# Attention steps in pairs on TensorE, four tiles of the head moved into the stream, and squares on VectorE

**Profiler page.** The page is one execution under the profiler, slowest core; times in us unless marked ns, Lnnn a source line. Parts: engine busy times, 40 slices in busy tenths (PEclk is TensorE's granted clock), DMA queues, the critical chain, the costliest instruction groups (busy, mean ns, idle before and its releaser), DMA issues.

```text
span 3227.2 us, 50271 instructions; the slowest of 8 cores (3219.4 to 3227.2 us)
## 1 busy us (share of the span) xinstructions
PE 2984.1 (92%) x16919; PEld 1289.7 (40%) x17216; DVE 1413.7 (44%) x2190; ACT 1767.8 (55%) x2267; POOL 157.4 (5%) x274
## 2 busy tenths in 40 slices
PE   2988999999998999999998899999999889999998
PEld 0333344444443344444443234444444333344443
DVE  0655344442265534453155544444316554445422
ACT  2687883431277887243048788524206878833321
POOL 0001000000000100000000000000000000000000
PEclk9998999999999999999999899999999989999999
DMA  8452263434372325434436234343334532334332
GB/s 173 107 85 43 66 107 69 85 69 79 67 145 51 61 66 96 77 72 81 78 89 110 47 78 90 67 91 67 72 72 109 89 51 66 58 63 82 76 70 77
DMA packets 77203, 258.38 MB, mean 80 GB/s; under 512 B 17568, under 2 KB 27424, under 8 KB 58016
## 3 DMA queue, kind: packets, MB, share of 16 engines
q0 software_dynamic: 47968, 207.18, 36.7%
q1 hardware_dynamic: 28992, 47.97, 4.2%
HBM read 420.33 MB, written 41.94 MB: 143 GB/s over the span
## 4 chain that ended last, share of the span: by engine, by line
PE 81%; issue 6%; DVE 5%; ACT 5%; DMA 1%; SPq 1%; ACTq 0%; DVEq 0%; another core or an unknown queue 0%
PE psall L839 14%; PE psall L826 12%; PE psall L688 11%; PE psall L776 10%; PE psall L647 7%; PE psall L746 6%; PE psall L786 5%; PE psall L810 3%; PE psall L582 3%; PE psall L694 2%; PE psall L642 2%; PE psall L757 2%; ACT pring L952 2%; PE psall L535 1%; SPq L1510 1%
## 5 line engine op out<-in xcount | busy, mean ns | idle before, releaser
L952 ACT ACTIVATE pring<-psall,sm_s 128x1024 bf16<-128x1024 f32 x864 | 941.7, 1113 | 146.9 <-PE psall L647 140.9
L688 PE MATMUL psall<-pring,arena 128*128 128x256 bf16 (+1 forms) x2500 | 506.8, 317 | 38.8 <-ACT rs L971 7.7
L826 PE MATMUL psall<-hT_s,wring 128*128 128x512 bf16 x2008 | 452.4, 384 | 16.3 <-ACT hT_s L891 13.8
L839 PE MATMUL psall<-arena,wring 128*128 128x512 bf16 x2008 | 450.4, 379 | 2.1
L776 PE MATMUL psall<-hT_s,wring 128*128 128x512 bf16 x1504 | 359.9, 379 | 8.4 <-ACT rf L1040 6.8
L874 ACT ACTIVATE sqb<-xT_s 128x512 bf16<-128x512 f32 x144 | 89.8, 626 | 498.3 <-DVE xT_s L1364 443.9
L647 PE MATMUL psall<-arena 64*128 64x256 bf16 (+1 forms) x2560 | 343.2, 320 | 5.1 <-ACT pring L952 4.7
L1040 ACT ACTIVATE rf<-psall,sm_s 128x512 f32<-128x512 f32 x192 | 131.5, 687 | 349.0 <-PE psall L776 349.0
L688 PEld LDWEIGHTS psall<-pring,arena 128*128 128x128 bf16 x2560 | 226.6, 99 | 212.3 <-issue 94.0
L826 PEld LDWEIGHTS psall<-hT_s,wring 128*128 128x128 bf16 x2048 | 202.2, 99 | 264.5 <-issue 30.1
L1377 DVE TENSOR_TENSOR arena<-rf 128x512 bf16<-128x512 f32 x256 | 176.5, 692 | 275.6 <-ACT rf L1058 275.6
(11 more groups left out here) (117 smaller groups left out, 2615.8 us busy)
## 6 DMA issues: line engine op xcount, KB each, us to landing
wring<-w_ff POOLq DMA_DIRECT2D x64, 1024.0 KB, 8.2
wring<-w_mod POOLq DMA_DIRECT2D x48, 1024.0 KB, 12.8
wring<-w_gb POOLq DMA_DIRECT2D x48, 768.0 KB, 6.8
wring<-w_qkv POOLq DMA_DIRECT2D x28, 1024.0 KB, 8.3
nv<-stage SPq DMA_DIRECT2D x72, 256.0 KB, 2.3
nkT<-stage SPq DMA_DIRECT2D x72, 256.0 KB, 2.3
wring<-w_o POOLq DMA_DIRECT2D x8, 1024.0 KB, 8.2
nf<-rbx POOLq DMA_DIRECT2D x16, 448.0 KB, 6.6
```

The lines of the kernel that those rows point to most:

```text
L688: mm = pe.matmul(ps[:, 4 + x, q0:q0 + n], v, pring[:, i % NP, x, o:o + n], start=st.first, stop=stop)
L826: mm = pe.matmul(bank(("F", l, j, h)), wv[:, k, j % 4 * 128:(j % 4 + 1) * 128], hT[:, k, h * 512:(h + 1) * 512], start=k == 0, stop=k == 7)
L839: mm = pe.matmul(bank(("E", l, c, h)), wv[:, j, :], arena[:, j * 1024 + h * 512:j * 1024 + (h + 1) * 512], start=j == 0, stop=j == 31)
L952: act.activation(out=pring[:, i % NP, :, :], in_=ps[:, 2 * (i % 2):2 * (i % 2) + 2, :], func=AF.Exp, bias=smc("mb", st.col), scale=0.125). ...
```

**Old kernel.**

| what | value |
|---|---|
| time of the kernel, two runs | 3233.44 and 3476.13 us, median 3354.79 |
| time of the profiled execution | 3228.26 us |
| span of the profile, slowest core | 3227.2 us |
| TensorE matmul busy | 2984.1 us (92%) |
| weight loads | 1289.7 us (40%) |
| ScalarE busy | 1767.8 us (55%) |
| VectorE busy | 1413.7 us (44%) |
| chain that ended last, TensorE's share | 81% |
| exponentials of the scores | x864, mean 1113 ns |

**Task.**

```python
for l in range(DEPTH):                                     # 4
    h = rmsnorm(xs, g_norm1[l]) * (1.0 + ms[1]) + ms[0]
    qa, ka, va, qb, kb, vb, qc, kc, vc, gates = project(h, w_in[l], b_gate[l])
    qa = apply_axial_rope(qa, rope)
    ka = apply_axial_rope(ka, rope)
    qb = apply_axial_rope(rmsnorm(qb, g_qnorm[l]), rope)
    kb = apply_axial_rope(rmsnorm(kb, g_knorm[l]), rope)
    oa = diff_attention(qa, concat(ka, cache_a_k), concat(va, cache_a_v), lam, ...)  # two softmaxes, subtracted
    ob = gqa_attention(qb, concat(kb, cache_b_k), concat(vb, cache_b_v))
    oc = neighbourhood_attention(qc, kc, vc, cache_c_k, cache_c_v, rel_bias[l])
    xs = xs + ms[2] * merge(oa, ob, oc, gates, w_branch_a[l], w_branch_b[l], w_branch_c[l], w_out[l])
    h2 = rmsnorm(xs, g_norm2[l]) * (1.0 + ms[4]) + ms[3]
    xs = xs + ms[5] * sq_relu_mlp(h2, w_ff1[l], w_ff2[l])
```

**Change tried.** In the parts of A and B the stream now goes by cycles of two steps: two steps' scores, then values of earlier steps with the modulation fill between them, then the other fills, then A's sums for the cycle's steps. C keeps one step a cycle. The tiles k and q of j = 2 and 3, second half, leave A's head and become fills of the stream, with VectorE doing their evictions and the copy of k. All ten tiles of B are filled in by units of five cycles, and C's projections begin one cycle after A's scores end. The squares of B's tiles move from ScalarE to VectorE.

```diff
+LATE_TILES = [("A", "k", 2, 1), ("A", "q", 2, 1), ("A", "k", 3, 1), ("A", "q", 3, 1)]
+
+
 def head_order():
 
     out = []
-    for h in range(2):
-        tiles = [("P", "A", d, j, h) for d in ("qk" if h == 0 else "kq") for j in range(4)]
-        for i in range(4):
-            out += tiles[2 * i:2 * i + 2]
-            if h == 0:
-                out.append(("V", "A", i))
-            elif i % 3 == 0:
-                out.append(("V", "A", 4 + i // 3))
-            if i == (3 if h == 0 else 1):
-                out.append(("V", "B", h))
+    tiles = [("P", "A", d, j, 0) for d in "qk" for j in range(4)]
+    for i in range(4):
+        out += tiles[2 * i:2 * i + 2] + [("V", "A", i)]
+    out += [("V", "B", 0), ("P", "A", "k", 0, 1), ("P", "A", "k", 1, 1), ("V", "A", 4), ("V", "B", 1),
+            ("P", "A", "q", 0, 1), ("P", "A", "q", 1, 1), ("V", "A", 5)]
...
+CYCLES = [(n, n + 1) for n in range(0, NA + NB, 2)] + [(n,) for n in range(NA + NB, NS)]
+NCY = len(CYCLES)
+CA, CB = NA // 2, (NA + NB) // 2
+VALUES_AT = (1, 2, 2, 3, 3, 4, 4, 4, 5, 5)
...
+    plan = [[] for _ in range(NCY + 8)]
     for i, st in enumerate(STEPS):
-        plan[i + LAG + (1 if st.first else 0)].append(i)
+        if st.mix == "C":
+            plan[CB + i - NA - NB + LAG + (1 if st.first else 0)].append(i)
+        else:
+            plan[i // 10 * 5 + VALUES_AT[i % 10]].append(i)
     return plan
...
+ROOM = ((3, 3, 5, 5, 4), (6, 8, 6, 6, 4))
+
 
 def fill_plan(last):
 
-    plan = [[] for _ in range(NS + 8)]
-    due = [(DONE_AT[("A", g)] + 6, g) for g in range(8)]
+
+    plan = [[] for _ in range(NCY + 8)]
     mods = [(0, b) for b in range(4, 12)] + ([] if last else [(1, b) for b in range(4)])
-    thirds = ((0, 3), (3, 6), (6, 8))
     for i, t in enumerate(V_LATE):
-        plan[i].append(Fill("V", ("A", t), 0, 8, 5 - i))
-    for i, name in enumerate([("B", "k", 0, 0), ("B", "k", 0, 1)] + [("B", "q", j, h) for j in range(2) for h in range(2)]):
-        n = 2 + 12 * i
-        for m, (k0, k1) in enumerate(thirds):
-            plan[n + m].append(Fill("P", name, k0, k1, 7))
-        plan[n + 4].append(Fill("R", name, 0, 0, 7))
-        plan[n + 6].append(Fill("Q", name, 0, 0, 7))
-        plan[n + 9].append(Fill("M", mods.pop(0), 0, 0, 7))
-    n = NA + LAG
-    vs = [("V", ("C", t)) for t in range(8)]
-    for i, name in enumerate([("B", "q", j, h) for j in (2, 3) for h in range(2)]):
-        kind, other = vs.pop(0)
-        for m, (k0, k1) in enumerate(thirds):
-            plan[n + m].append(Fill("P", name, k0, k1, 7))
-            plan[n + 3 + m].append(Fill(kind, other, k0, k1, 6))
-        plan[n + 4].append(Fill("R", name, 0, 0, 7))
-        plan[n + 5].append(Fill("Q", name, 0, 0, 7))
-        n += 7
-    for at, g in due:
-        while plan[at]:
-            at += 1
-        plan[at].append(Fill("S", (g,), 0, 0, 7))
-    use = 0
-    cs = vs + [("P", ("C", d, j, h)) for j in range(4) for d in "kq" for h in range(2)]
+        plan[0].append(Fill("V", ("A", t), 0, 8, 5 - i))
+    tiles = LATE_TILES + [("B", "k", 0, 0), ("B", "k", 0, 1)] + [("B", "q", j, h) for j in range(4) for h in range(2)]
+    for u, name in enumerate(tiles):
+        n = 5 * u
+        if u:
+            plan[n].append(Fill("P", name, 0, 3, 7))
+        plan[n + 1].append(Fill("P", name, 3 if u else 0, 8, 7))
+        if u < 8:
+            plan[n + 2].append(Fill("M", mods.pop(0), 0, 0, 7))
+        plan[n + 2].append(Fill("R", name, 0, 0, 7))
+        if name[0] == "B":
+            plan[n + 3].append(Fill("Q", name, 0, 0, 7))
+    for g in range(8):
+        plan[DONE_AT[("A", g)] + 4].append(Fill("S", (g,), 0, 0, 7))
+    cs = [("V", ("C", t)) for t in range(8)] + [("P", ("C", d, j, h)) for j in range(4) for d in "kq" for h in range(2)]
+    both = 5 * len(tiles)
+    bank, n, k, room = 6, CA + 1, 0, 0
     for kind, name in cs:
-        for k0, k1 in thirds:
-            plan[n].append(Fill(kind, name, k0, k1, (6, 7)[use % 2]))
-            n += 1
-        use += 1
-    n += 2
+        while k < 8:
+            room = room or (3 if n >= CB else ROOM[n >= both][n % 5])
+            k1 = min(8, k + room)
+            plan[n].append(Fill(kind, name, k, k1, bank))
+            room -= k1 - k
+            k = k1
+            if not room:
+                n += 1
+        k = 0
+        if n >= both:
+            bank = 13 - bank
+        elif room:
+            n, room = n + 1, 0
+    n = max(n + 2, CB + 4)
     while mods:
-        plan[n].append(Fill("M", mods.pop(0), 0, 0, (6, 7)[use % 2]))
-        use += 1
+        plan[n].append(Fill("M", mods.pop(0), 0, 0, bank))
+        bank = 13 - bank
         n += 6
-    assert n < NS + 8
+    assert n < NCY + 8
...
-        seen = {("kv", l, "B")}
+        seen = {("kv", l, "B"), ("q", l, "A"), ("k", l, "A")}
...
+        def pe_sums(pe, l, which):
 
             for i in which:
                 st = STEPS[i]
-                mix, g = st.mix, st.g
-                pe.wait_ge(EXP.sem, EXP.at(l, i))
-                if st.mask is not None:
-                    pe.wait_ge(PRM.sem, PRM.at(l, i))
                 if st.first:
-                    if g:
-                        pe.wait_ge(RAW.sem, RAW.at(l, mix, g - 1))
-                        pe.wait_ge(LND.sem, LND.at("den", l, mix, g - 1))
-                    elif mix != "A":
-                        pe.wait_ge(RAW.sem, RAW.at(l, "A" if mix == "B" else "B", 7))
-                        pe.wait_ge(LND.sem, LND.at("den", l, "A" if mix == "B" else "B", 7))
-                    else:
-                        pe.wait_ge(EVD.sem, EVD.at("V", l, "A", 7))
-                        pe.wait_ge(LND.sem, LND.at("N", l, 0, 0))
...
+        def pe_cycle_values(pe, l, which):
+
+            for i in which:
+                pe_values(pe, l, i, which if i == which[-1] and STEPS[i].mix != "A" else ())
+            if which and STEPS[which[0]].mix == "A":
+                pe_sums(pe, l, which)
+
         def pe_stream(pe, l):
-            for n in range(NS):
-                pe_scores(pe, l, n)
+
+
+            for n in range(NCY):
+                for i in CYCLES[n]:
+                    pe_scores(pe, l, i)
+                which = VALUES[n]
+                if n >= CB or len(which) < 2:
+                    for f in FILLS[l][n]:
+                        pe_fill(pe, l, f)
+                    pe_cycle_values(pe, l, which)
+                    continue
+                pe_values(pe, l, which[0], ())
                 for f in FILLS[l][n]:
-                    pe_fill(pe, l, f)
-                if VALUES[n]:
-                    pe_values(pe, l, VALUES[n])
+                    if f.kind == "M":
+                        pe_fill(pe, l, f)
+                sums = STEPS[which[0]].mix == "A"
+                for i in which[1:]:
+                    pe_values(pe, l, i, which if i == which[-1] and not sums else ())
+                for f in FILLS[l][n]:
+                    if f.kind != "M":
+                        pe_fill(pe, l, f)
+                if sums:
+                    pe_sums(pe, l, which)
...
-            if f.kind == "P" and f.name[0] == "B" and f.k1 == 8:
-                act.wait_ge(EVD.sem, EVD.at("P", l, *f.name))
-                act.activation(out=sqb[:, f.name[3] % 2, :], in_=rf[:, 0, :], func=AF.Square).then_inc(
-                    SQD.sem, SQD.done(("P", l) + f.name))
-            elif f.kind == "Q":
+            if f.kind == "Q":
...
-            for n in range(NS + 4):
-                if n < NS:
-                    act_exp(act, l, n)
-                for mix, g in UNITS:
-                    e = DONE_AT[(mix, g)]
-                    if n == e:
-                        act_unit_ln(act, l, mix, g)
-                    if n == e + 1:
-                        act_unit_recip(act, l, mix, g)
-                    if mix == "A" and n == e + 5:
-                        act_unit_square(act, l, g)
+            for n in range(NCY + 4):
+                for i in CYCLES[n] if n < NCY else ():
+                    act_exp(act, l, i)
                 if n:
                     for f in FILLS[l][n - 1]:
                         act_fill_later(act, l, f)
+                for mix, g in UNITS:
+                    if n == DONE_AT[(mix, g)] + 1:
+                        act_unit_recip(act, l, mix, g)
+                    if mix == "A" and n == DONE_AT[(mix, g)] + 3:
+                        act_unit_square(act, l, g)
                 for f in FILLS[l][n]:
                     act_fill(act, l, f)
+                for mix, g in UNITS:
+                    if n == DONE_AT[(mix, g)]:
+                        act_unit_ln(act, l, mix, g)
...
+        def dve_late_tile_sum(dve, l, f):
+
+            _, dst, j, h = f.name
+            name = ("P", l) + f.name
+            c0, c1 = h * 512, (h + 1) * 512
+            dve.wait_ge(EVD.sem, EVD.at(*name))
+            if dst == "q":
+                dve.tensor_tensor(out=QT("A", j, c0, c1), in0=rf[:, 1, :], in1=rf[:, 2, :], op=ALU.add).then_inc(
```

(112 more changed lines are left out.)

**Forecast.** TensorE was taken to set the order in the attention stream, with ScalarE close behind. 3233 - 66 (pairs) - 16 (moved tiles) - 25 (waits) + 24 (first modulation block) gave about 3150 us, range 3085 to 3215.

**Effect.** Slower: a run takes 2.3% more time than it did.

The changed kernel takes 3303.55 us (median of 9 runs) against 3230.98 us (median of 8 runs): ratio 1.0227, 95% interval 1.0215 to 1.0239, so slower by 2.3%, or 73 us. Some runs of both kernels were disturbed and left out of the ratio.

The account below looks back on a forecast made before the run.

Parts of the forecast that it names:

- The step that failed: Attention stream: rotations and sums a cycle of 3 us after their producer, squares off ScalarE; 20 to 25 us of waits go.
- The weights: Start of A: the first modulation block, wanted in cycle 2, lands late; 6 us a layer, 24 us in all, lost.
- the moved tiles: Four tiles from the head, 1.95 us each with the rotation, fill part of TensorE's idle time in A; 16 us saved.
- The pairs: TensorE in A and B: paired steps save shape changes of about 0.11 us; 88 us in four layers, counted as 66.
- the discount: Saving from paired steps in A and B cut from 88 to 66 us, since ScalarE at 84 to 86% leaves little room.
- The named rival: Second score of each pair waits for exponential two steps back: 0.4 us in 320 cycles, 128 us, about 3270; slower 0.07.

**Why the prediction was wrong.**

I forecast 3150 us (3085 to 3215), faster by 2.5%. The kernel took 3303.6 us, slower by 2.3%.

**The main cause.** In mix A, a modulation block and the rotation that follows it in the same cycle use one PSUM bank, and VectorE, working in order, took the block out only after six operations (3.8 us) for a finished unit (ten steps of A). TensorE waited 3.15 us, 28 times (88.1 us on one core), with the next scores and ScalarE behind it, and each time the clock fell to half for a stretch, during the wait or within about 0.5 us of its end (half clock in A 202 us, 64 before). Doing that one 0.16 us eviction first, with nothing else changed, took the kernel from 3303.6 to 3251.7 us. The second cause is the first modulation block, which had not landed when TensorE came to it: with the blocks used five cycles later the kernel took 3264.7 us. With both mended the kernel took 3204.2 us, 0.8% faster than before.

**The step that failed.** I wrote that rotations and square sums would come a cycle after their producer and that 20 to 25 us of waits would go. Waits of that kind did go: in A on core 0 the rotations and square sums of the kernel before waited 52.4 us in all, and of these waits none is left there. But I checked the rotation's wait for its operand and not its wait for the bank. In the changed kernel its operand was there, and its bank was not (88.1 us): TensorE's idle time in A rose from 71 to 128 us on core 0, the opposite sign. The diff had both facts: the block placed just ahead of the rotation in the same bank, and all six unit operations moved together into the pass before the one that evicts the block.

**The weights.** I forecast that TensorE would wait 6 us a layer for the first modulation block, 24 in all, since it is wanted so early. It waited 5.3 to 7.5 us, 25.8 in all. The size of the wait was right, its price was not: using the blocks five cycles later gave 39 us, 31.9 of it in A, where half clock is 31.5 us shorter, and 8.5 in B. The load started when the last late tile of v was staged; the slots held by the moved tiles made the second block's load wait, and no run shows what that costs.

**The pairs.** I counted 66 us from 0.11 us per saved change of shape. The change is real: two steps' scores hold TensorE 0.54 us, one step's 0.32. The Trainium skill's page "TensorEngine Tiling (Array Packing)", section "Key Properties", says that changing the tiling mode drains TensorE; no row shows a drain as such, and the rows agree in that each change adds about 0.11 us. But a stage bound by waits does not hand over the time its instructions save. With the waits of this design mended by the two edits, undoing the pairs made the kernel faster by 10.7 us (3193.5 against 3204.2); with VectorE's unit operations split as well, it made it slower by 14.9 us. B kept 8 to 10 us of the 36 that I counted for it before the discount: with the two edits, pairs make its matmul time 20.0 us shorter on core 0 and its idle time 8.9 us longer. In A they make the matmul time 16.3 us shorter, where I had counted 53, and the idle time 36.0 us longer: scores waited for an exponential 63 times in pairs and 10 times in single steps, and single steps gave TensorE work to do while VectorE finished.

**The named rival.** I priced the wait of a pair's second score for the exponential of the step two back at up to 0.4 us a cycle, 128 us (which makes 3278 us with my sum; I wrote about 3270). All waits of scores for exponentials measured 21.0 us in the changed kernel, against 5.2 before. So it is not what made the kernel slower, but with the two edits it is 34.9 us, 24.4 of them in A, and part of why A gained only 2 us on the kernel before. That this rival's 3270 lies nearer to the measured time than my 3150 is chance.

**The moved tiles.** I counted on 1.95 us for each of the four tiles a layer that left the head, half of it gained. The head fell by 31 us, as 16 tiles at 1.95 us give. What A paid for them is in A's sum and was not isolated, and neither were the squares that moved to VectorE. Of the 91 us that A grew on core 0, 57 are idle time; in the other 35 the moved tiles, the saved changes of shape and the half clock are mixed.

**What stays open.** C became 14 us longer. The trace shows a wait of 3.4 to 5.2 us in three layers, 12.6 in all on core 0, for the second modulation block of the next layer: GpSimd issues it behind a bias load that waits for C's scores. It was not tried.

**What to carry to other kernels.**

When fills share a bank, list for each one what must leave the bank before it and where that eviction stands in the other engine's program; a 0.16 us eviction behind 3.8 us of work that nobody waits for is a 3 us hole in the engine that sets the time. A schedule made for denser issue has fewer places to hide such a hole, so price the waits before counting saved instructions. When a weight block is wanted earlier than before, compare that moment with the one at which its load can start and the time to landing: here it was wanted 9 us into the stage, while its load could start at 6.7 us and took 10.1.

**What the runs showed of the hardware.**

In two of these kernels the granted clock followed how idle time was spread, not its sum. Both had TensorE idle for nearly as long in A on core 0, 46.4 and 49.6 us (unpaired steps, without and with the split of VectorE's operations). In the first the waits within a unit are 0.5 to 1.8 us and half clock is 17.1 us. In the second the longest is one of 1.8 to 2.3 us in each unit in which a tile of B is filled in, half clock is 81.9 us, and A is 27.3 us longer, of which 3.2 us are idle time. A wait of each, TensorE in the second layer, first of the kernel without the split:

```profile
993.88 0.60 PE L699 MATMUL psall<-pring,arena 128*128 128x512 bf16 x2
995.90 0.38 PE L750 MATMUL psall<-sqb,bones 128*128 128x512 bf16 x1 [1.42 <-DVE rf L1320]
996.21 0.41 PE L712 MATMUL psall<-pring,ones 128*64 128x512 bf16 x2
996.55 0.39 PE L658 MATMUL psall<-arena 64*128 64x256 bf16 x4
```

```profile
1004.55 0.61 PE L699 MATMUL psall<-pring,arena 128*128 128x512 bf16 x2
1007.12 0.38 PE L746 MATMUL psall<-tmpb,permb 128*128 128x512 bf16 x1 [1.97 <-DVE mT L1191]
1007.43 0.56 PE L712 MATMUL psall<-pring,ones 128*64 128x512 bf16 x2
1007.92 0.61 PE L658 MATMUL psall<-arena 64*128 64x256 bf16 x4
```

After 1.42 us of waiting four scores of 256 columns show 0.39 us, the full clock. After 1.97 us the same four show 0.61, at a granted clock of 0.50. In the changed kernel all 32 waits for the block's eviction or landing in A on core 0, 2.65 to 7.5 us each, came with a stretch at 1.2 GHz, which began during the wait or within about 0.5 us of its end. With the eviction done first, 25 us less idle time on core 0 (128.1 to 103.0) shortened A there by 56.7 us, and half clock fell from 208.2 to 78.5 us.

The Trainium skill's page "TensorE: Matmul & The Clock Gate", section "A second HAM failure mode: psum-queue depth-cycling", describes short idle times between matmul groups that make the clock go back and forth; these traces agree: each of the 28 waits for the bank came with a stretch at half clock, 202 us in A against 64. What exactly decides whether a wait near 2 us brings the clock down was not settled: in the first of the two kernels waits of 1.65 to 1.74 us did, once in each layer, and one of 1.82 us did not, and in the second one of 1.97 us did not.
